# Trunk layer on eight cores: first norm's sums taken in four parts, first chunks scaled one step earlier

### What is the reference?

```python
mod = (jax.nn.silu(c) @ w_ada[l] + b_ada[l]).reshape(B, 3 * N_SUB, 1, D)

h = modulate(rms_norm(x, g_ffn1[l]), mod[:, 0], mod[:, 1])      # h * (1 + scale) + shift
x = x + 0.5 * mod[:, 2] * swiglu(h, w_ffn1_gu[l], w_ffn1_down[l])
...
def rms_norm(x, g):
    y = xf * lax.rsqrt(jnp.mean(xf * xf, axis=-1, keepdims=True) + EPS)
    return y * g

def swiglu(h, w_gu, w_down):
    g, u = jnp.split(h @ w_gu, 2, axis=-1)
    return (jax.nn.silu(g) * u) @ w_down
```

### Which lines change?

The sums go to banks 0 to 2 and are taken four chunks at a time, behind modulation pairs 2, 3, 4 and 5, each group waiting for the squares of its own chunks. The pairs keep banks 6 and 7. The chunk work starts behind pair 7 instead of pair 8, chunk numbers per pair are given by a table, and VectorE's order is turned round: the chunks of a step, whose modulation columns come from earlier pairs, are scaled before it turns to the step's own pair. Only chunk 15 is scaled after pair 15; chunk 12, 13 stand alone behind pairs 13, 14. The number of matmuls, loads and bytes is the same.

```diff
--- before.py
+++ after.py
@@ -267,6 +267,9 @@
     AB, CB = NORM2[:2], NORM2[2]
     QUNITS = [("q", c, tb) for tb in range(2) for c in range(4)] + [("q", c, tb) for c in range(4, 8) for tb in range(2)]
     QKUNITS = [(*u, *TB2[u[2]]) for u in QUNITS] + [("k", v, tb, *TB1[tb]) for v in range(2) for tb in range(3)]
+
+    SUMS_AT = {2: 0, 3: 4, 4: 8, 5: 12}
+    KCS = {7: (0, 1), 8: (2, 3), 9: (4, 5), 10: (6, 7), 11: (8, 9), 12: (10, 11), 13: (12,), 14: (13,), 15: (14, 15)}
     SUMS_AFTER = {4: [0], 5: [1, 2], 6: [3, 4], 7: [5, 6]}
 
 
@@ -310,30 +313,33 @@
                         o = e.matmul(banks[b][:, i:i + 1], t[:, kc, :], sc[:, kc:kc + 1], start=kc == 0, stop=kc == 15)
                     o.then_inc(*up("ada", (i, c)))
                     give(("ada", i, c), "ada", (i, c))
+                if c in SUMS_AT:
+                    e.wait_ge(*at("const", 0))
+                    for tb, (b0, b1) in enumerate(TB1):
+                        if c == 2:
+                            K.bank(("st", 0, tb), tb)
+                        for kc in range(SUMS_AT[c], SUMS_AT[c] + 4):
+                            e.wait_ge(*at("sq_a", (0, kc)))
+                            o = e.matmul(banks[tb][:, 0:b1 - b0], ones, hT[:, kc, b0:b1], start=kc == 0, stop=kc == 15)
+                        if c == 5:
+                            o.then_inc(*up("stat", (0, tb)))
                 if c == 7:
-                    e.wait_ge(*at("const", 0))
-                    e.wait_ge(*at("sq_a", (0, 15)))
-                    for tb, (b0, b1) in enumerate(TB1):
-                        b, before = K.bank(("st", 0, tb), 6 + tb % 2)
-                        e.wait_ge(*K.empty(before))
-                        for kc in range(NCH):
-                            o = e.matmul(banks[b][:, 0:b1 - b0], ones, hT[:, kc, b0:b1], start=kc == 0, stop=kc == 15)
-                        o.then_inc(*up("stat", (0, tb)))
                     for part in "gu":
                         tiles[part] = cols(take(("f1", part, 0)))
                     for tb in range(3):
                         for part in "gu":
-                            K.bank(("f1", part, 0, 0, tb))
-                if c >= 8:
-                    for kc in (2 * c - 16, 2 * c - 15):
-                        e.wait_ge(*at("h_a", (0, kc)))
-                        for tb, (b0, b1) in enumerate(TB1):
-                            for part in "gu":
-                                key = ("f1", part, 0, 0, tb)
-                                o = e.matmul(banks[K.held[key]][:, 0:b1 - b0], tiles[part][:, kc, :], hT[:, kc, b0:b1],
-                                             start=kc == 0, stop=kc == 15)
-                                if kc == 15:
-                                    o.then_inc(*up("gu", key))
+                            _, before = K.bank(("f1", part, 0, 0, tb))
+                            if before is not None:
+                                e.wait_ge(*K.empty(before))
+                for kc in KCS.get(c, ()):
+                    e.wait_ge(*at("h_a", (0, kc)))
+                    for tb, (b0, b1) in enumerate(TB1):
+                        for part in "gu":
+                            key = ("f1", part, 0, 0, tb)
+                            o = e.matmul(banks[K.held[key]][:, 0:b1 - b0], tiles[part][:, kc, :], hT[:, kc, b0:b1],
+                                         start=kc == 0, stop=kc == 15)
+                            if kc == 15:
+                                o.then_inc(*up("gu", key))
             for part in "gu":
                 give(("f1", part, 0), "gu", ("f1", part, 0, 0, 2))
 
@@ -634,7 +640,7 @@
                 e.activation(out=hT[:, c, :], in_=xT[:, c, :], func=AF.Square).then_inc(*up("sq_a", (0, c)))
             e.wait_ge(*at("const", 0))
             for tb, (b0, b1) in enumerate(TB1):
-                root_of_sums(0, tb, banks[6 + tb % 2][:, 0:b1 - b0], rstd[:, b0:b1])
+                root_of_sums(0, tb, banks[tb][:, 0:b1 - b0], rstd[:, b0:b1])
             for c in range(NCH):
                 e.wait_ge(*at("nt_d", (0, c)))
                 e.activation(out=hT[:, c, :], in_=(tmpA, tmpB)[c % 2], func=AF.Identity, bias=mod[:, c:c + 1],
@@ -835,21 +841,22 @@
                                        in1=gs_v[0][:, c:c + 1], op0=ALU.add, op1=ALU.mult).then_inc(*up("modp", c))
                 K.empties(("adap", c), "modp", c)
 
-            for c in range(8):
+            def scaled(ch):
+                if ch >= 2:
+                    e.wait_ge(*at("h_a", (0, ch - 2)))
+                e.wait_ge(*at("modp", ch))
+                e.scalar_tensor_tensor(out=(tmpA, tmpB)[ch % 2], in0=xT[:, ch, :], scalar=a_v[0][:, ch:ch + 1], in1=rstd,
+                                       op0=ALU.mult, op1=ALU.mult).then_inc(*up("nt_d", (0, ch)))
+
+            for c in range(7):
                 pair(c)
             e.wait_ge(*at("rs", (0, 2)))
-            e.wait_ge(*at("modp", 7))
-            for c in range(8, NCH):
+            for c in range(7, NCH):
+                for ch in KCS[c]:
+                    if ch < 15:
+                        scaled(ch)
                 pair(c)
-                if c == 15:
-                    e.wait_ge(*at("modp", 15))
-                for ch in (2 * c - 16, 2 * c - 15):
-                    if ch >= 2:
-                        e.wait_ge(*at("h_a", (0, ch - 2)))
-                    if 8 <= ch < 14:
-                        e.wait_ge(*at("modp", ch))
-                    e.scalar_tensor_tensor(out=(tmpA, tmpB)[ch % 2], in0=xT[:, ch, :], scalar=a_v[0][:, ch:ch + 1], in1=rstd,
-                                           op0=ALU.mult, op1=ALU.mult).then_inc(*up("nt_d", (0, ch)))
+            scaled(15)
 
         def t(k, blk, c):
             b0, b1 = NORM2[blk]
```

### Where does the old version spend its time?

How to read it: one execution, slowest core, us unless ns; L and a number is a source line. 1 busy time by engine, 2 the same in 40 slices (tenths; PEclk the granted TensorE clock), 3 DMA queues, 4 the chain that set the end, 5 groups by cost and what they waited for, 6 DMA issues and landing times.

```text
span 2961.2 us, 45655 instructions; the slowest of 8 cores (2952.8 to 2961.2 us)
## 1 busy us (share of the span) xinstructions
PE 2728.5 (92%) x16166; PEld 1405.2 (47%) x16166; DVE 1395.3 (47%) x2316; ACT 420.9 (14%) x708; POOL 303.8 (10%) x531
## 2 busy tenths in 40 slices
PE   0499999999999999895779999988999999999999
PEld 0256666666666664452344334443444444444444
DVE  0211556555655654524332554425155555555554
ACT  1310000000000001555321000015000000000000
POOL 1111010101000000005210000010000000000000
PEclk9889999999999999995789999999999999999999
DMA  9988676756464652445664544473444434444452
GB/s 207 177 139 131 104 109 106 116 85 102 79 105 78 95 88 42 79 72 103 104 108 86 100 86 80 85 121 58 84 73 72 78 68 83 81 76 71 72 86 114
DMA packets 76824, 281.48 MB, mean 95 GB/s; under 512 B 8640, under 2 KB 9280, under 8 KB 76352
## 3 DMA queue, kind: packets, MB, share of 16 engines
q0 software_dynamic: 71280, 257.98, 53.0%
q1 hardware_dynamic: 5328, 20.60, 2.0%
HBM read 528.10 MB, written 8.39 MB: 181 GB/s over the span
## 4 chain that ended last, share of the span: by engine, by line
PE 89%; DMA 3%; DVE 2%; ACT 2%; issue 2%; another core or an unknown queue 1%; SPq 0%; POOL 0%; DVEq 0%; ACTq 0%; POOLq 0%
PE ps L380 43%; PE ps L358 26%; PE ps L567 8%; PE ps L446 5%; PE ps L571 4%; DMA xT_s<-xT 1%; PE ps L293 1%; PE ps L333 1%; PE ps L540 0%; ACT hT L654 0%; PE ps L346 0%; DMA ring<-w_q 0%; DVE tmpA L851 0%; ACT tmpA L757 0%
## 5 line engine op out<-in xcount | busy, mean ns | idle before, releaser
L380 PE MATMUL ps<-hT,ring 128*128 128x384 bf16 (+1 forms) x6944 | 1312.9, 348 | 9.6 <-ACT hT L654 9.6
L873 DVE SCALAR_TENSOR_TENSOR xT_s<-ps,der,xT_s 128x384 f32<-128x384 f32 (+1 forms) x1712 | 1031.1, 671 | 93.8 <-PE ps L358 92.7
L380 PEld LDWEIGHTS ps<-hT,ring 128*128 128x128 bf16 x6944 | 678.7, 98 | 609.7 <-issue 15.9
L358 PE MATMUL ps<-act,ring 128*128 128x384 bf16 (+2 forms) x3520 | 684.5, 348 | 4.5 <-DMA ring<-w_f_down 4.5
L894 DVE TENSOR_TENSOR act<-sg,ps 128x384 bf16<-128x384 f32 (+1 forms) x220 | 133.5, 608 | 862.2 <-PE ps L380 849.3
L358 PEld LDWEIGHTS ps<-act,ring 128*128 128x128 bf16 x3520 | 340.2, 98 | 315.3 <-issue 8.2
L685 ACT ACTIVATE sg<-ps 128x384 f32<-128x384 f32 (+1 forms) x220 | 117.1, 533 | 1693.0 <-PE ps L380 1692.6
L567 PE MATMUL ps<-hT,ring 128*128 128x512 bf16 x1024 | 233.2, 381 | 1.6 <-ACT mixedT L780 1.2
L1078 POOL DMA_DIRECT2D ring<-w_f_gu x176 | 92.9, 528 | 846.3 <-PE ps L380 677.1
L1032 DVE TENSOR_TENSOR tmpB<-tmpA,ps 128x512 f32<-128x512 f32 x64 | 44.0, 688 | 261.9 <-PE ps L571 249.4
L567 PEld LDWEIGHTS ps<-hT,ring 128*128 128x128 bf16 x1024 | 100.0, 98 | 125.0 <-issue 7.2
(11 more groups left out here) (99 smaller groups left out, 943.1 us busy)
## 6 DMA issues: line engine op xcount, KB each, us to landing
ring<-w_f_gu POOLq DMA_DIRECT2D x176, 512.0 KB, 7.8
ring<-w_ada POOLq DMA_DIRECT2D x144, 512.0 KB, 8.8
ring<-w_f_down POOLq DMA_DIRECT2D x88, 512.0 KB, 7.4
xT_s<-xT SPq DMA_DIRECT2D x16, 576.0 KB, 44.0
ring<-w_ga POOLq DMA_DIRECT2D x16, 512.0 KB, 7.3
ring<-w_up POOLq DMA_DIRECT2D x16, 512.0 KB, 6.9
ring<-w_gb POOLq DMA_DIRECT2D x16, 512.0 KB, 8.9
ring<-w_o POOLq DMA_DIRECT2D x16, 512.0 KB, 6.0
```

The costliest lines, as they stand in the source:

```text
L358: o = e.matmul(banks[b][:, 0:n], t[:, m * 128:(m + 1) * 128], src, start=i == 0, stop=i == len(parts) - 1)
L380: o = e.matmul(banks[b][:, 0:n], tiles[part, j][:, kc, :], hT[:, kc, b0:b1], start=kc == 0, stop=kc == 15)
L873: e.scalar_tensor_tensor(out=xT[:, m, b0:b1], in0=banks[b][:, 0:b1 - b0], scalar=gate_v[gate][:, m:m + 1], in1=xT[:, m, b0:b1], op0=ALU.mu ...
```

### What were the times without the change?

| what | value |
|---|---|
| time, median of 3 runs | 2960.98 us (2958.13 to 3154.3) |
| the profiled execution's own time | 2963.55 us |
| its span, slowest of 8 cores | 2961.2 us (cores 2952.8 to 2961.2) |
| TensorE busy | 2728.5 us (92% of the span) |
| chain that ended last | PE 89%, DMA 3%, DVE 2%, ACT 2%, issue 2% |
| mean granted TensorE clock | 0.964 |
| sums of squares, L320 | 93.02 to 103.72 us |
| first matmul of the main loop, L380 | 168.5 us |

### What did the forecast say?

Tile landings were to bound the stage before the main loop: last tile 88 + 56 = 144 us, main loop near 150 instead of 168.7, saving 18.7 us less 1 to 2 us; forecast 2944 us, range 2936 to 2956.

### Did it help?

The edit saved 0.58% of the run time.

The changed kernel takes 2942.67 us (median), the kernel before 2959.76 us in the same rounds: ratio 0.9942, 95% interval 0.9922 to 0.9961. That is 17.1 us less, 0.6%. Part of the executions of almost every kernel here, of the kernel before too, were disturbed and lay 20 us or more above the rest: the medians quoted for the experiments leave all of these out (in the rounds above that gives 2958.95 us before and 2942.17 us after), the intervals only the worst of them.

A forecast was written before the change was run, and what follows sets the result against it.

The forecast's parts named there:

- The two limits: Stage before the main loop: transfers bind to 88 us, then eight serial steps of 8.1 us; after the change, landings set the end.
- The sum: Stage before the main loop: last tile at 144 us plus its last round, main loop near 150 instead of 168.7 us.
- the roots near 97 us: Sums: twelve of sixteen squares summed while tiles are awaited, the last four near 89 us; roots ready 8 us sooner.
- the last tile at 144 us: Tile landings: behind pair 7 at 88 us come 18 tiles at 3.1 us, 56 us in all.
- 6 us behind it: Behind the last tile: 1.0 us for the pair, 0.2 columns, 1.43, 1.26 and 2 us for one chunk.
- The main loop was to start near 150 us: End of the modulation stage: main loop starts near 150 us instead of 168.7, 18.7 us sooner.
- The allowance that was not needed: Start of the main loop: 1 to 2 us off the 18.7 for gate and up tiles wanted as soon as they land.
- its 18.7: Stage before the main loop: main loop near 150 us instead of 168.7, a saving of 18.7 us.
- the roots ready 8 us sooner: Sums behind the modulation pairs: roots ready near 97 us, 8 us sooner than before.
- The way in which it might have gone wrong: TensorE waiting from pair 5: late slots, dry queue, tiles slip 9 us, 2970 us; doubted, no chance of its own given.
- the lower level for every step: TensorE's steps behind the roots: about 5 us each, 4.00 for the chunk matmuls and 1.0 for the pair.

### Why was the prediction right?

**The cause.** Nearly all of the 17.1 us come from one turned order on VectorE. Before, each of eight steps had VectorE take up the new modulation pair first and only then scale two chunks whose columns were there already (in the last step alone chunk 15 needs the pair itself). The pair's matmuls stood on TensorE behind twelve chunk matmuls, so the engines worked in a ring: pair 0.8 us, columns 0.2, scaling 1.43, shift 1.26, matmuls 4.0, and about 0.4 us between them, 8.1 us a step and 65 us for eight. Turning that order alone, in the kernel before, took off 16.0 us (ratio 0.9946, 0.9932 to 0.9960) of the 17.1 us that the whole change takes off (0.9942, 0.9922 to 0.9961), on another chip and beside the kernel before there.

**The two limits.** The prediction said that the chain bound the stage before and the landings of the tiles would bind it after. Both were shown by loading 16 of the tiles by half: in the kernel before this left the time where it was (2959.14 and 2960.09 beside 2959.25 us, with the DMA share from 120 to 140 us down from 1.03 to 0.59; the stage began its steps 2 us sooner, and they took the same), in the changed kernel it took off 15.9 us. The busy DMA engines of the kernel before were fetching ahead, not holding anybody up.

**The sum.** The prediction put the roots near 97 us: they came at 96.7. It put the last tile at 144 us, as 18 tiles of 3.1 us behind the 88 us of pair 7: it was used at 143.2. It put 6 us behind it, for one round of pair, columns, scaling, shift and six matmuls: 143.23 to 149.28 is 6.05. The main loop was to start near 150 us and started at 149.08, 19.4 us sooner than before. On the rate of the tiles, the Trainium skill, DMA: Bandwidth & Descriptors, Specifications, gives about 358 GB/s of HBM per core. The trace agrees: the tiles land in bf16 at 171 GB/s, which is 342 GB/s of f32 read (an estimate: twice the bytes written, as f32 is converted to bf16 on the way), so the new limit has little slack above it.

**The allowance that was not needed.** The prediction took 1 to 2 us off its 18.7 because the next gate and up tiles would be wanted as soon as they land. The chain shows no wait there: the last six chunk matmuls (147.21 and 2.08) run straight into the main loop's 16.10 us. The stage saved 19.4 us in the two profiled executions, the medians moved by 17.1, and the part from the main loop on took the same (2791.9 us beside 2792.7). The profiled execution of the kernel before (2963.55 us) lay 3.8 us above the median of its runs (2959.76), that of the changed one (2942.67) on it; the part from the main loop on spreads over 8 to 11 us between the cores, so these runs do not say where the 2.3 us between stage and medians lie. So that the forecast of 2944 us came within 1.3 us of 2942.67 is partly luck: a saving 0.7 us too small in the stage, and 1 to 2 us taken off for a wait that is not there.

**What the split is worth.** The prediction saw the roots ready 8 us sooner, but its sum goes by the landings alone and has no term for these 8 us. That was right: with the end set by landings, an earlier start of the steps only makes TensorE wait longer for tiles later. Without the split, but with all else, the kernel took 2940.53 us, 18.7 under the kernel before, though there the first chunk matmuls came only 2.6 us later than with it. The split alone gave 5.9 us (2953.36 us; interval of the ratio 0.9934 to 1.0018), because then the serial steps start 5.8 us sooner and stay serial. In the whole change it is worth nothing that these runs can measure.

**The way in which it might have gone wrong.** The prediction feared that slots given back late, while TensorE waits behind pair 5 for the last squares, would let the transfers run dry and cost 9 us. TensorE did stand still for 13.14 us, and pair 7 was done 7.7 us later, but the DMA share stayed at 1.01 from 60 to 80 us and 1.04 from 80 to 100 us. The two loads requested last before the pause, at 75.4 us, took 34.5 us (median) to land, so the queue held more work than the 20 us until the next request, at 95.55 us, could use up.

### What carries over to other kernels?

Where engines pass work round in a ring, look at what each one's next instruction waits for and whether the work behind it needs that; putting the work whose inputs are there ahead of the wait can free the whole ring at no cost. Before counting two improvements of one stage together, ask what binds once the first is in: a part that only moves the start is worth nothing when arrivals set the end. A DMA share near 1 does not say that transfers bind; halve some of them and see whether the time moves.

### What did the runs show of the hardware?

TensorE's clock rose where the prediction had counted on the lower level for every step. Twelve chunk matmuls take 4.00 us at the lower level (granted clock 0.50 from 97 to 104 us, that is 1.2 GHz) and 2.11 us at 112 us, in a stretch with 0.92 granted (104 to 115 us), mostly at the upper level of 2.4 GHz; TensorE had been busy almost without a break from 99.80 us. It fell again once the engine stood waiting for tiles (0.62 from 115 to 149 us). The Trainium skill, TensorE: Matmul & The Clock Gate, What's actually happening, says that the lower level is the state at rest and that activity lifts it; the rows agree. This let TensorE catch up with the tiles sooner, and with landings as the limit the low clock at the end cost about 1 us: the last six matmuls took 2.08 us, where six took 1.14 us in the quick stretch.

The sums scattered over 37 to 95 us bring many short bursts, and the granted clock of 80 to 100 us reads 0.50. Most of that time the engine waits for data anyway. The last nine matmuls of the sums, which the roots wait for, took 3.04 us at this level; by the 2.11 us of twelve such matmuls in the quick stretch they would take about 1.6 (an estimate). As the landings set the end, nothing of the time shows it.
